# Prompt attention: the short block's weighted values directly behind the long block's

## The diff under test

At the second head's short block (n % 4 == 3), TensorE now issues the weighting of the long block and, directly after it, that of the short block; before, the short block's weighting came one loop step later, behind the next unit's transposes and scores. ScalarE likewise makes both output copies in that step, behind the exponential of unit n + 3; before, the second came one step later. Nothing else changes.

```diff
@@ TensorE
                     if n + AT_AHEAD < len(units):
                         scores(n + AT_AHEAD)
-                    if finished(n - 1):
+                    if n % 4 == 3:
                         weighted(n - 1)
+                        weighted(n)
                     if n % 4 == 1 and n > 4:
                         output_turned(n - 3)
                         output_turned(n - 2)
@@ ScalarE
                     if n + AT_AHEAD < len(units):
                         exponentials(n + AT_AHEAD)
-                    if finished(n - 1):
+                    if n % 4 == 3:
                         output_out(n - 1)
+                        output_out(n)
                     if n % 16 == 3 and n > 3:
                         pair_stored(n // 16 - 1)
```

## What the kernel has to compute

```python
def block(i):                       # 128 queries
    qn = lax.dynamic_slice_in_dim(q_nope, qs, Q_BLOCK, axis=1)
    qr = lax.dynamic_slice_in_dim(q_rope, qs, Q_BLOCK, axis=1)
    s = (jnp.einsum('bqhd,bkhd->bhqk', qn, k_nope) + jnp.einsum('bqhd,bkd->bhqk', qr, k_rope)) * scale
    s = jnp.where(kpos[None, :] <= qpos[:, None], s, -jnp.inf)
    p = jax.nn.softmax(s, axis=-1)
    return jnp.einsum('bhqk,bkhd->bqhd', p.astype(v.dtype), v)
```

## Baseline

| what | value |
|---|---|
| median of three runs | 2413.09 us (2411.18 to 2415.38) |
| span of the profiled execution | 2410.7 us |
| busy in the span: TensorE, VectorE, ScalarE | 94%, 48%, 30% |
| prompt attention, 428 to 472 us: TensorE, VectorE, ScalarE busy | 41.91, 31.06, 24.08 us of 44 |
| granted TensorE clock there | 1.00 |
| one output copy of ScalarE (L1288), median | 268 ns |

### Its profile

One profiled execution on the slowest core, in us unless ns is written; L12 is line 12 of the kernel. 1 busy time (PEld: TensorE's weight loads), 2 busy tenths in 40 slices (PEclk: granted clock), 3 DMA queues, 4 the chain that ended last, 5 costly groups with the idle time before them and its releaser, 6 DMA issues. The chain is left out here.

```text
span 2410.7 us, 39658 instructions
## 1 busy us (share of the span) xinstructions
PE 2259.3 (94%) x14524; PEld 1160.4 (48%) x14524; DVE 1159.3 (48%) x2954; ACT 730.1 (30%) x1454; POOL 337.2 (14%) x514
## 2 busy tenths in 40 slices
PE   7999998989999999999699999898989999999986
PEld 3555555657455433333255555455655544333323
DVE  3454545665786322222345554566658752222226
ACT  2555554543211111000145555544423111100012
POOL 1021006830000300000100000297000030000011
PEclk9999999999999999999899999999999999999998
DMA  9567127643510969999753321566324156999976
GB/s 341 171 247 260 60 58 195 186 98 119 194 57 5 368 246 372 406 420 420 273 178 94 123 77 53 149 199 147 130 74 150 32 206 273 360 374 409 420 302 248
DMA packets 229642, 511.87 MB, mean 212 GB/s; under 512 B 60614, under 2 KB 138382, under 8 KB 204088
## 3 DMA queue, kind: packets, MB, share of 16 engines
q1 hardware_dynamic: 181192, 385.63, 44.4%
q0 software_dynamic: 27136, 85.62, 10.1%
q10 hardware_dynamic: 21120, 38.07, 4.2%
HBM read 382.90 MB, written 126.32 MB: 211 GB/s over the span
## 5 line engine op out<-in xcount | busy, mean ns | idle before, releaser
L519 PE MATMUL pj_zp<-pj_w,pj_xT 128*128 128x512 f32 (+1 forms) x1280 | 503.0, 539 | 9.1 <-DMA pj_w<-in_w_in 9.1
L519 PEld LDWEIGHTS pj_zp<-pj_w,pj_xT 128*128 128x128 f32 x1280 | 224.6, 191 | 206.8 <-issue 190.7
L2353 PE MATMUL op_bank<-ex_wgu,h 128*32 128x512 f32 x2688 | 297.1, 594 | 4.6 <-DMA ex_wgu<-in_e_up 4.6
L2176 PE MATMUL op_bank<-op_wout,op_hT 128*128 128x512 f32 x512 | 226.8, 601 | 1.5 <-DVE op_hT L2645 1.5
L2900 DVE TENSOR_TENSOR ex_h<-ex_sil,op_bank 128x256 f32<-128x256 f32 x42 | 17.7, 421 | 368.7 <-ACT ex_sil L2544 368.7
L2353 PEld LDWEIGHTS op_bank<-ex_wgu,h 128*32 128x32 f32 x2688 | 84.7, 110 | 191.9 <-issue 188.8
L2373 PE MATMUL op_bank<-ex_wd,ex_hT 128*32 128x512 f32 x1344 | 156.3, 606 | 8.7 <-DMA ex_wd<-in_e_down 7.2
L2176 PEld LDWEIGHTS op_bank<-op_wout,op_hT 128*128 128x128 f32 x512 | 97.3, 193 | 118.9 <-issue 116.4
L2544 ACT ACTIVATE ex_sil<-op_bank 128x256 f32<-128x256 f32 x42 | 16.1, 384 | 426.6 <-PE op_bank L2353 426.6
L1276 ACT ACTIVATE at_p<-at_s,at_nmx 128x640 f32<-128x640 f32 (+7 forms) x128 | 94.9, 741 | 159.0 <-DVE at_nmx L1239 158.6
L2248 PE MATMUL op_bank<-op_wpg,op_hT 128*128 128x512 f32 x256 | 112.7, 593 | 0.0
(11 more groups left out here) (496 smaller groups left out, 3471.2 us busy)
## 6 DMA issues: line engine op xcount, KB each, us to landing
ex_wgu<-in_e_gate SPq DMA_DIRECT2D x64, 1024.0 KB, 11.5
ex_wgu<-in_e_up SPq DMA_DIRECT2D x64, 1024.0 KB, 14.8
ex_wd<-in_e_down SPq DMA_DIRECT2D x64, 1024.0 KB, 18.4
h<-scratch_XR SPq DMA_DIRECT2D x42, 512.0 KB, 17.0
scratch_XR<-pj_zero POOLq DMA_DIRECT2D x38, 512.0 KB, 7.7
pj_w<-in_w_in SPq DMA_DIRECT2D x8, 2048.0 KB, 18.0
pc_ckv<-in_cache_ckv SPq DMA_DIRECT2D x200, 64.0 KB, 2.1
cv_cch<-scratch_Z POOLq DMA_DIRECT2D x48, 256.0 KB, 4.2
```

The source lines that it names most:

```text
L519: last = pe.matmul(zp[c % ZB][:, 0:cn], xT[:, t % 2, k, :], w[:, k, c0:c0 + cn], start=(k == 0), stop=(k == KC - 1), skip_group_check=True)
L2176: last = pe.matmul(op[n][:, :], hT[:, t, c, :], wout[:, c, n * 512:(n + 1) * 512], start=(c == 0), stop=(c == KC - 1))
L2353: last = pe.matmul(gu[q % 2][part], xT[q % 2][:, c, part], wgu[s][:, :, c, :], start=(c == 0), stop=(c == KC - 1), skip_group_check=True)
```

## Timing with the edit

The kernel now needs 2.1% more time.

The changed kernel takes 2463.51 us (median of four runs, 2458.91 to 2467.82) against 2412.14 us of the kernel before (median of four): 51.4 us more, ratio 1.0213 with a 95% interval of 1.0201 to 1.0225. The profiled execution has a span of 2462.9 us.

A forecast was written before the change was run, and what follows sets the result against it. The prediction took TensorE's queue, nearly always busy, to set the pace of the prompt's attention. A loss of 30 x 1.7 = 50 us on the kernel before gave 2462 us, range 2442 to 2482.

The forecast's parts named there:

- the short weighting would not start earlier: Prompt's attention: ScalarE's output copy still stands behind the exponential, so the short weighting would still start near 460.22.
- the transposes and scores, now behind it, come 3.2 us late: TensorE's queue in a turn: next unit's transposes and scores start at 461.30 instead of 458.14, behind the short weighting.
- 1.7 us of this is lost in a turn: Following transposes start at 462.9 instead of 461.24; over 30 turns, 30 x 1.7 = 50 us.
- the clock might add to it: TensorE's idle of about 2 us may lower its granted clock, adding to the loss; no size given.
- the last turn of a layer loses nothing: Last of 16 turns in each of two layers has no exponential ahead and should lose nothing.
- ScalarE's earlier copies give back a little at most: Output transposes after the attention's weightings get their copies earlier, giving back a little at most; no size given.
- The way to the other side: Earlier output copies remove 7.9 us of waiting and slack absorbs displaced transposes: 2405 us; chance of faster by over 0.2%: 0.05.

## Review

### Why the prediction was right in its sum, and where its steps were off

**The main cause.** The changed kernel takes 51.4 us more (2463.51 against 2412.14) because TensorE waits for ScalarE's copy of the long block's output, which in 30 of the 32 turns stands in ScalarE's queue behind an exponential, and nothing is left on TensorE that could run meanwhile: the transposes and scores that did so before now stand behind the short weighting. The waits of the weightings for that copy went from 7.9 us (20 of them) to 51.5 us (32), 1.45 us more for each of the 30 turns. With the copy moved ahead of the exponential, and TensorE's order left as changed, the kernel took 2429.11 us and this wait was 19.0 us. With the long block's output in another PSUM bank as well, so that the short weighting needs no copy, it took 2412.98 us, against 2410.74 us of the kernel before, run beside both.

**That the short weighting would not start earlier: right.** The prediction held that nothing in the chain from scores over maximum and exponential to the copy comes earlier. In the turn that it was worked out from (blocks 4 and 3, first layer), the short weighting started 3.31 us after the long one in the kernel before and 3.19 us in the changed one.

**That the transposes and scores, now behind it, come 3.2 us late: right.** In that turn the next transposes started 1.23 us after the start of the long weighting in the kernel before and 4.20 us in the changed one, 3.0 us late.

**That 1.7 us of this is lost in a turn, as the following transposes no longer have the short weighting ahead of them: a little too much at full clock.** In the changed kernel the turn of the working ran partly at half clock; the turn after it runs at full clock in both kernels. From its long weighting to that of the following turn, in the kernel before and then in the changed one:

```profile
466.97 1.30 PE L1203 MATMUL at_o<-at_pT,first_v 128*32 128x128 f32 x40
...
477.39 1.52 PE L1203 MATMUL at_o<-at_pT,first_v 128*32 128x128 f32 x48
```

```profile
484.55 1.30 PE L1203 MATMUL at_o<-at_pT,first_v 128*32 128x128 f32 x40
...
496.39 1.52 PE L1203 MATMUL at_o<-at_pT,first_v 128*32 128x128 f32 x48
```

That is 10.42 and 11.84 us: 1.42 us lost. The working set the lengths of rows end to end, though they overlap (the short weighting was counted at 1.08 us, and the next transposes started 1.01 us after it), and kept the short weighting's start at 3.31 us where it came at 3.19. Over all turns TensorE's idle time in the attention grew by 48.2 us, 1.6 us for each of the 30 turns that the prediction counted; 43.6 of it is the wait for the output copy, and the rest ended with other waits.

**That the clock might add to it: right, but its term was left out of the sum.** The same instructions kept TensorE busy 7.4 us longer in the attention. The granted clock fell to half there five times in the changed kernel, four of them directly behind the wait for the output copy, and once in the kernel before; a stretch at half clock at the start of the first layer was longer as well. With 48.2 us of idle time this makes 55.6 us in the attention; the rest of the span is 3.4 us shorter. So the forecast of 50 us came out near 51.4 with a turn slightly over-sized and two smaller terms outside its sum; that these nearly cancel is luck. How much of the 7.4 us hangs on the wait itself was not measured.

**That the last turn of a layer loses nothing: right for this wait.** It has no exponential ahead of its copy. In the changed kernel it waited 0.59 us in the first layer and 0.61 in the second, and 0.59 in both before; the other turns waited 1.37 to 1.91 us in the changed kernel.

**That ScalarE's earlier copies give back a little at most: consistent.** The output transposes waited 6.9 us for their copies before and 2.1 after. With TensorE's half of the change alone they waited 37.2 us, and the kernel took 2471.62 us; yet TensorE's idle time in its attention (85.2 us) was not above that of the whole change (86.4); TensorE was busy longer there, 306.0 us against 299.6. With ScalarE's half alone the kernel took 2441.07 us, since the two output copies then hold up ScalarE's copy of the next turned probabilities and the transposes behind it wait 34.4 us for those copies, against 1.5 us.

**The way to the other side, a gain to 2405 us, did not come.** It needed the loop's slack to absorb the displaced transposes and the 7.9 us of waiting to go. The displaced work cost little only when the wait in front of it was taken away, in the run at 2412.98 us; and there no weighting waited for a copy any more, yet the time was still about 2 us above the kernel before.

### What to carry to other kernels

When two pieces of work on one engine need a round trip through another between them, the work that stands between them may not be in the way: here it covered the round trip. Before putting them together, look where in the other engine's queue the answer stands, and what that engine must finish first; here one small copy behind an exponential cost 33 of 51 us, and moving only that copy ahead gave them back. Try both halves of a change alone as well: here they cost 61 and 30 us by two different waits and did not add up.

### What the runs showed of the hardware that was not expected

The granted clock fell to half behind waits of less than 2 us, but only behind some. In the changed kernel, around the wait for the output copy that ends at 474.72 us (blocks 4 and 3, first layer), in the view by windows:

```profile
core 0: us, PE busy (x) PEld busy (x) DVE busy (x) ACT busy (x) POOL busy (x), PEclk, DMA share, GB/s
...
474.00:476.00 2.00, 1.28 (x34) 1.11 (x35) 0.00 (x0) 0.61 (x4) 1.89 (x5) 1.00 0.48 122
476.00:478.00 2.00, 2.00 (x7) 1.03 (x6) 0.36 (x2) 0.73 (x2) 1.89 (x4) 0.55 0.73 179
478.00:480.00 2.00, 2.00 (x7) 1.38 (x6) 1.22 (x4) 0.26 (x1) 0.64 (x2) 0.60 1.04 277
480.00:482.00 2.00, 1.84 (x11) 1.27 (x10) 1.09 (x2) 1.00 (x3) 1.84 (x5) 1.00 1.01 226
```

TensorE was idle for 1.89 us before 474.72. Then two score matmuls took 1.91 us where they took 1.02 in the same turn of the kernel before: 1.2 instead of 2.4 GHz. This turn is 13.02 us long from long weighting to long weighting, against 10.06 before. It happened directly behind 4 of the 32 waits, of 1.85 to 1.89 us (a further fall, at 1756 us, came after 2.11 us of idle time that a copy of turned probabilities ended); others as long (1.91 us before 487.76) were followed by full clock. It isn't peculiar to the change: in the kernel before the clock fell once in the same way, behind 1.63 us of idle time that ends at 405.63 us, and the window from 408 to 410 us lies at 0.50.

The Trainium skill, "TensorE: Matmul & The Clock Gate", section "What's actually happening", says that the gate passes either half or all of the pulses. The trace agrees: the windows above lie at 1.00, or at 0.55 and 0.60 where a stretch at half clock fills most of one. Its section "HAM oscillation — how this bites in real kernels" tells of a kernel in which the clock falls at every wait for data, and these waits are about 3 to 5 us long; here, behind waits of 1.91 us at most, it fell at 4 of 32.
